# The attention's q and k projections with hi and lo activations in one matmul of 512 columns

**Profile.** One profiled execution on the slowest core, in us unless ns is written; L12 is line 12 of the kernel. 1 busy time (PEld: TensorE's weight loads), 2 busy tenths in 40 slices (PEclk: granted clock), 3 DMA queues, 4 the chain that ended last, 5 costly groups with the idle time before them and its releaser, 6 DMA issues.

```text
span 395.1 us, 5889 instructions
## 1 busy us (share of the span) xinstructions
PE 384.0 (97%) x2381; PEld 341.7 (86%) x2381; DVE 239.7 (61%) x302; ACT 198.6 (50%) x244; POOL 35.6 (9%) x47
## 2 busy tenths in 40 slices
PE   7899999999999999999999999999999999999992
PEld 6799999777999999998888888888888888888882
DVE  2788867648619658577459574836647366473224
ACT  4772997354666444453346472642716437163023
POOL 3896010000000010000100000000000000000002
PEclk9999999999999999999999999999999999999998
DMA  8996276853543588736334838458283572930002
GB/s 273 317 318 215 64 238 225 258 167 117 165 154 131 189 317 284 249 112 214 107 106 136 290 129 297 137 183 252 78 307 123 196 234 88 314 106 0 0 2 106
DMA packets 52620, 71.11 MB, mean 180 GB/s; under 512 B 2261, under 2 KB 41209, under 8 KB 52601
## 3 DMA queue, kind: packets, MB, share of 16 engines
q1 hardware_dynamic: 52456, 70.57, 54.5%
q10 hardware_dynamic: 144, 0.26, 0.2%
HBM read 69.78 MB, written 1.05 MB: 179 GB/s over the span
## 4 chain that ended last, share of the span: by engine, by line
PE 93%; DMA 2%; ACT 1%; SPq 1%; DVE 1%; issue 0%; POOLq 0%; POOL 0%; ACTq 0%
PE pa L1051 19%; PE pa L1053 10%; PE pp L1060 9%; PE pp L1061 9%; PE pp L1062 9%; PE pp L1040 7%; PE pp L1041 7%; PE pp L1042 7%; DMA w_raw<-in_w_in 2%; PE pp L1280 1%; PE pp L1279 1%; PE pp L1278 1%; PE pa L1280 1%; PE pa L1279 1%; PE pa L1278 1%; PE pa L1312 1%
## 5 line engine op out<-in xcount | busy, mean ns | idle before, releaser
L683 DVE TENSOR_TENSOR w_lo<-w_raw,w_hi 128x2048 fp32r<-128x2048 f32 x38 | 86.7, 2294 | 37.7 <-ACT w_hi L409 37.7
L409 ACT ACTIVATE w_hi<-w_raw 128x2048 fp32r<-128x2048 f32 x38 | 72.7, 1915 | 15.8 <-DMA w_raw<-in_w_in 8.7
L1051 PE MATMUL pa<-hT,w_hi 128*128 128x512 f32 x320 | 79.9, 392 | 0.0
L1040 PE MATMUL pp<-hT,w_hi 128*128 128x256 f32 x240 | 68.8, 287 | 0.5 <-DVE w_lo L683 0.5
L1041 PE MATMUL pp<-hT,w_hi 128*128 128x256 f32 x240 | 67.9, 283 | 0.0
L1042 PE MATMUL pp<-hT,w_lo 128*128 128x256 f32 x240 | 67.9, 283 | 0.0
L1051 PEld LDWEIGHTS pa<-hT,w_hi 128*128 128x128 f32 x320 | 58.2, 189 | 10.8
L996 DVE TENSOR_TENSOR w_lo<-w_raw,w_hi 128x2048 fp32r<-128x2048 f32 x24 | 53.6, 2286 | 8.9 <-ACT w_hi L649 8.9
L1040 PEld LDWEIGHTS pp<-hT,w_hi 128*128 128x128 f32 x240 | 46.0, 192 | 1.1 <-DVE w_lo L683 0.7
L1053 PEld LDWEIGHTS pa<-hT,w_lo 128*128 128x128 f32 x320 | 43.7, 190 | 3.1
L1041 PEld LDWEIGHTS pp<-hT,w_hi 128*128 128x128 f32 x240 | 46.0, 192 | 0.0
(11 more groups left out here) (196 smaller groups left out, 533.2 us busy)
## 6 DMA issues: line engine op xcount, KB each, us to landing
w_raw<-in_w_in SPq DMA_DIRECT2D x21, 1024.0 KB, 5.3
w_raw<-in_w_ffn_gate SPq DMA_DIRECT2D x11, 1024.0 KB, 5.4
w_raw<-in_w_ffn_up SPq DMA_DIRECT2D x11, 1024.0 KB, 6.4
w_raw<-in_w_ffn_down SPq DMA_DIRECT2D x11, 1024.0 KB, 6.8
w_raw<-in_w_o SPq DMA_DIRECT2D x4, 1024.0 KB, 7.8
w_raw<-in_w_out_attn SPq DMA_DIRECT2D x2, 1024.0 KB, 5.1
w_raw<-in_w_out_mlstm SPq DMA_DIRECT2D x2, 1024.0 KB, 5.7
x_sb<-in_x SPq DMA_DIRECT2D x2, 512.0 KB, 3.8
```

What stands on the lines that cost most here:

```text
L409: nc.scalar.activation(w_hi[:, slot_of(c), :], w_raw[:, c % RAW, :], ACT.Copy).then_inc(hi_ready, 1)
L683: nc.vector.tensor_tensor(w_lo[:, slot_of(c), :], w_raw[:, c % RAW, :], w_hi[:, slot_of(c), :].bitcast(F32), ALU.subtract).then_inc(lo_rea ...
L1040: mm(o, hi[:, w], hT_hi[:, k, :], start=(k == 0), stop=False)
L1051: mm(banks[:, f, :], w_hi[:, s, w[k]], hT[:, k], start=(k == 0), stop=False)
```

**Starting point.**

- median of 3 runs: 397.33 us (396.68 to 397.66)
- the profiled execution: 397.28 us, span 395.1 us
- TensorE busy: 384.0 us, 97% of the span
- VectorE, ScalarE, GpSimd busy: 239.7, 198.6, 35.6 us
- granted TensorE clock, mean: 0.995
- from one matmul's start to the next, 256 columns (33 us): 0.12 us
- the same, 512 columns (262 us): 0.227 us
- TensorE's share of the chain that ended last: 93%

**Task.**

```python
h = rms_norm(x, mix_norm_g)
proj = h @ w_in
(q_a, k_a, v_a, q_m, k_m, v_m, o_m, i_m, f_m, g_a, g_m) = split(proj)
y_a = moba_attention(q_a, k_a, v_a, slopes)          # 8 heads of 64
qk_m = silu(causal_depthwise_conv(concat([q_m, k_m]), conv_qk))   # width 4
h_m = mlstm_chunkwise(q_m, k_m, v_m, i_m + b_i, logsigmoid(f_m + b_f))   # 4 heads of 128
y_m = layer_norm(h_m * sigmoid(o_m))
x = x + (sigmoid(g_a) * (y_a @ w_out_attn) + sigmoid(g_m) * (y_m @ w_out_mlstm)) @ w_o
x = x + (silu(h2 @ w_ffn_gate) * (h2 @ w_ffn_up)) @ w_ffn_down,   h2 = rms_norm(x, ffn_norm_g)
out = rms_norm(x, final_norm_g)
```

**Change tried.** Chunks 4 to 7 use `split_chunk`: for each half of 128 features, eight matmuls of `w_hi` by 512 columns (hi and lo activations side by side) fill one whole bank, then eight of `w_lo` by 256 columns are added to the bank's first half. A chunk so takes two banks, 0 and 1 or 2 and 3. ScalarE copies the second halves of both banks, VectorE adds the first halves. TensorE waits for other counts: chunk 4 for `conv_step` 12 (before 6), chunk 5 for 24 (before 12), chunks 6 and 7 for the sums of chunks 4 and 5 (before `conv_step` 18 and 24). VectorE's copy of the gate columns moves from its round 4 to round 5.

```diff
             def copy_qk(c):
+
                 b, h = divmod(c, 2)
                 act.wait_ge(chunk_used, c + 1)
                 ft = 4 * (b - 2) + 2 * h
-                nc.scalar.activation(qk_a[:, ft:ft + 2, :],
-                                     pp[:, 2 * (b % 2) + h, :].rearrange("p (f n) -> p f n", f=2),
-                                     ACT.Copy).then_inc(proj_free[b % 2], 1)
+                nc.scalar.activation(qk_a[:, ft:ft + 2, :], pp[:, 2 * h:2 * h + 2, S:2 * S], ACT.Copy
+                                     ).then_inc(qk_rest, 1)
...
+            def sum_qk(c):
+
+                b, h = divmod(c, 2)
+                ft = 4 * (b - 2) + 2 * h
+                part = qk_a[:, ft:ft + 2, :]
+                dve.wait_ge(qk_rest, c - 3)
+                nc.vector.tensor_tensor(part, pp[:, 2 * h:2 * h + 2, 0:S], part, ALU.add).then_inc(proj_free[h], 1)
+
...
-                if c == 4:
+                if c == 5:
                     dve.wait_ge(cols_turned, 1)
                     nc.vector.tensor_copy(rcol[:, :], pa[:, 1, 0:16]).then_inc(rcol_set, 1)
...
                 if c < 4:
                     conv(c)
+                elif c < 8:
+                    sum_qk(c)
...
-                    elif b >= 2:
-                        pe.wait_ge(conv_step, 6 * (c - 3))
+                    elif b == 2:
+                        pe.wait_ge(conv_step, 12 * (h + 1))
+                    elif b == 3:
+                        pe.wait_ge(proj_free[h], 1)
                     if c == 1:
                         pe.wait_ge(vcol_set, 1)
-                    feature_chunk(c, pp[:, 2 * (b % 2) + h, :]).then_inc(chunk_used, 1)
+                    if b in (2, 3):
+                        split_chunk(c, pp[:, 2 * h:2 * h + 2, :]).then_inc(chunk_used, 1)
+                    else:
+                        feature_chunk(c, pp[:, 2 * (b % 2) + h, :]).then_inc(chunk_used, 1)
...
                         if h == 0:
-                            pe.wait_ge(proj_free[b % 2], 2 * (b // 2 - 1) - 1 + t)
+                            pe.wait_ge(proj_free[b % 2], max(2 * (b // 2 - 1) - 1 + t, 2))
```

More of the change, by code:

```diff
@@ L195, in build @@
         silu_done = sem("silu_done")
+        qk_rest = sem("qk_rest")
         gates_done = sem("gates_done")
```

**Predicted.** The prediction took TensorE to bound the stage: +9.0 first wait, +2 clock, +1.8 second wait, -0.8 saved gives +12.0 us, 409.3 us, range 405.5 to 412.5; chance of slower 0.98.

**Outcome.** Slower: a run takes 3.8% more time than it did.

| | before | after |
|---|---|---|
| median | 397.32 us (396.68 to 397.66) | 412.65 us (410.37 to 413.19) |
| profiled execution, span | 397.28, 395.1 us | 413.19, 411.0 us |
| granted TensorE clock, mean | 0.995 | 0.979 |

The change makes the kernel slower: ratio 1.0378, interval 1.0361 to 1.0395, 15.3 us. The median lies 0.15 us above the range of the prediction.

A forecast was written before the change was run, and what follows sets the result against it.

The forecast's parts named there:

- Main cause: Ahead of chunk 5, TensorE newly waits for both convolutions reading banks 2 and 3, behind VectorE's gate rows; about 9.0 us.
- second wait: Ahead of chunk 7, TensorE waits for the sum of chunk 5 to near 70.5 us, not 68.7; about 1.8 us more.
- The first wait: Ahead of chunk 5, TensorE stands still from near 44.0 us until the last convolution ends at 53.03; about 9.0 us.
- The clock behind the first wait: In chunk 5, after the clock falls in the gap ahead of it, an estimated 2 us lost before it rises.
- The saving: TensorE's matmuls in chunks 4 to 7: 5.55 us a chunk instead of 5.76, 0.8 us for four.
- The other side: Not slower: last two convolutions right behind their chunks, conv_step 24 by 44 us, only the saving left, 396.5 us; faster 0.01, same 0.01.

**Why the prediction was right, and where a step fell short.**

The prediction was 12.0 us more, 409.3 us; measured were 412.65 us, 15.3 us more than the 397.32 before. Direction, main cause and most of the size held; one term was missing and one was too small, and together they put the time 0.15 us above the range of 405.5 to 412.5.

**Main cause: held.** The main cause of the loss is a new wait of TensorE. A two-bank chunk takes banks in pairs, so chunk 5 must wait until VectorE's last two convolutions have read banks 2 and 3, and these stand behind the gate rows in VectorE's program. TensorE stood still for 10.1 us. The kernel before with nothing changed but these waits took 408.70 us against 396.75 us, 12.0 us more. The other 3.3 us of the changed kernel came with its second wait: without that one it took 408.79 us. With the gate rows' arithmetic mostly left out the changed kernel's wait fell to 3.0 us and its time to 402.25 us.

**The first wait, forecast as 9.0 us: 10.3 us, too small.** From the end of chunk 4, 44.1 us, chunk 5 was 10.3 us away (10.1 of them are counted as the wait). The step that failed is taking the end of the last convolution, 53.03 us, from one record as fixed. In the profiled execution it ended at 54.24, mostly because ScalarE got chunk 4 of the weights from the DMA 1.1 us later (25.63 against 24.55 us). In the kernel before TensorE needed that convolution only for chunk 7, which began at 57.95 us, 4.9 us after it, so that such a lag would not have shown; in the changed kernel it lands in the time. In the records of three of the variants, with the gate rows in place, that convolution ended at 53.4, 53.6 and 53.7 us, so a part of the miss belongs to the one profiled execution, the slowest of its four. The four times of the changed kernel spread over 2.8 us, those of the kernel before over 1.0 us.

**The clock behind the first wait, forecast as 2 us: 2.3 us, held.** That the clock falls was read from the end of the kernel before; the 2 us were an estimate without a working, so that the size came out is partly luck. Chunk 5 took 7.93 us and chunk 4 took 5.59. With 80 unused matmuls filling the gap the granted clock stayed 1.00 and chunk 5 took 5.7 us. The Trainium skill, in "TensorE: Matmul & The Clock Gate", Part 1 (The HAM clock gate), names two states of the engine's clock, 1.2 GHz after idleness and 2.4 GHz after sustained work; the trace agrees, with 0.50 in the late gap and the first 4.5 us of chunk 5, and 1.00 from 60 to 62.3 us.

**The second wait, forecast as 1.8 us: 2.0 us, held.** Chunk 7 waits for the sum of chunk 5, whose copy stood behind eight exponentials that themselves wait for gate columns taken behind the delayed chunk 5. With the copy moved ahead of the exponentials the wait vanished, nothing later took it back, and the time was 408.79 us.

**The missing term: the clock fell a second time, 1.65 us.** The prediction gave the second wait no cost in clock. In the changed kernel's record the clock was 0.50 from 73 to 76 us and chunk 7 took 7.24 us against 5.59. It did not fall behind the same wait, 1.95 us long, in the record with the first gap filled or in that with the gate rows cut short; there chunk 7 took 5.65 us at 1.00. The Trainium skill says in the same part of "TensorE: Matmul & The Clock Gate" that the window in which activity is watched runs free of the kernel, so that the same kernel can meet it differently in each run; it says so of the rise at a kernel's start. The runs here agree as far as they go: the executions with the gate rows cut short ranged from 401.21 us at a mean clock of 0.997 to 404.40 at 0.988. Of the changed kernel's own four, the fastest, 410.37 us, had the highest mean clock, 0.984 against 0.979 or 0.980. Whether that one lacked the second fall was not recorded, so what decides a fall in a gap of 2 us stays open.

**The saving, forecast as 0.8 us: 0.7 us.** A two-bank chunk took 5.59 us and a one-bank chunk 5.76, 0.17 us each. It is read from the trace only; no run had the two-bank chunks without a wait. With the same long wait and no second one, the two forms came out alike, 408.79 us with two-bank chunks and 408.70 with one-bank chunks. What is saved ahead of chunk 5 is waited away, since VectorE sets its start; the 0.5 us saved behind it were offset in those two records, where the two-bank kernel's chunk 5 began 0.3 us later and lost 2.6 us to the clock against 2.0.

The terms close for the profiled execution. Chunk 4 began 0.3 us later; +10.3 wait, +2.3 clock, +2.1 wait with its restart, +1.65 clock, -0.7 saved gives 15.9 us, the difference of the two spans (411.0 - 395.1). Waiting and clock cost 16.4 us against 0.7 us saved.

**The other side, 396.5 us, did not come.** It needed the last two convolutions done by 44 us. Even with the gate rows' arithmetic mostly left out they ended at 46.7 us, since two splits of 2.3 us and two convolutions of 2.4 us lie there anyway.

**What to carry to other kernels.**

Where a form takes twice the buffers, write down for each new wait which instruction of the other engine ends it, and when, before counting the matmuls saved: an engine with much idle time (VectorE was 61% busy) can still be 10 us late at one point, where its program holds unrelated work ahead of the release. Once TensorE hangs on such a release, a fall of the clock adds to the gap (1.5 to 2.6 us here), and a load that lands later than in another run, which slack had hidden before, can show in the time.

**What the runs showed of the hardware.**

- A gap of TensorE of 1.9 to 2.0 us was followed by 1.2 GHz in one record (0.50 from 73 to 76 us, 1.65 us lost) and by full clock in two others with the same gap. In the first the clock was still 1.00 in the gap and 0.50 behind it. A gap of 3.0 us had 0.50 in the first 2.5 us of the chunk behind it, and cost 1.5 us; gaps of 9.3 to 10.1 us cost 2.0 to 2.6 us.
- Doing useless matmuls in a gap of 10 us kept the clock up and returned 2.3 us in the chunk behind it.
